# A final norm in two wide products, and a recurrence's halo work one query tile later

### What is the reference?

```python
def rmsnorm(t, w):
    tf = t.astype(jnp.float32)
    tf = tf * lax.rsqrt(jnp.mean(tf * tf, axis=-1, keepdims=True) + EPS)
    return (tf * w.astype(jnp.float32)).astype(t.dtype)
...
def hgrn2(h, w_in, w_out, g_norm, lb):
    proj = h @ w_in
    q = jax.nn.silu(proj[..., :REC_F_DIM].astype(jnp.float32))
    f = lb + (1.0 - lb) * jax.nn.sigmoid(fl)
    kk = 1.0 - f
    logf = jnp.log(f)
...
    def step(state, xs):
        G = jnp.cumsum(gt, axis=2)
        inter = jnp.einsum("bhtk,bhkv->bhtv", qt * jnp.exp(G), state)
...
        new_state = jnp.exp(G_last[:, :, 0, :])[..., None] * state + jnp.einsum(
            "bhsk,bhsv->bhkv", kt * jnp.exp(G_last - G), vt)
        return new_state, inter + intra
...
def reference(x, c, ...):
    for i in range(DEPTH):
...
        x = x + g2 * conv_ffn(h, ffn_w_in[i], ffn_conv_w[i], ffn_conv_b[i], ffn_w_out[i])
    return rmsnorm(x, final_norm_w)
```

### What was edited?

In the recurrence, TensorE's two transposes come after query tiles 2 and 3 in place of 1 and 2, its two updates after tiles 5 and 6 in place of 4 and 5, and VectorE forms the two states after its copies of tiles 5 and 6. In the final norm VectorE multiplies each tile of x by the norm's weight once its square has been taken; after the reciprocal root, two products of 4 tiles each take the place of eight of one tile.

```diff
                 for h in range(H):
                     own_job(R_Q + h, T_RQ + h)
-                    if h in (1, 2):
-                        big("transpose", h - 1)
-                    elif h in (4, 5):
-                        big("update", h - 4)
+                    if h in (2, 3):
+                        big("transpose", h - 2)
+                    elif h in (5, 6):
+                        big("update", h - 5)
...
                     copy_own(rq[:, h], R_Q + h, T_RQ + h)
                     if first:
                         ada.sum_at(dve, st, T_RQ + h)
-                    if h in (4, 5):
-                        new_state(h - 4)
+                    if h in (5, 6):
+                        new_state(h - 5)
...
             def end_dve(dve, st):
+
+                for k in range(KT):
+                    dve.wait_ge(n_out.sq_ready, k + 1)
+                    ins = dve.tensor_scalar(x[:, k, own:], x[:, k, own:], vec[:, C_FINAL + k:C_FINAL + k + 1], None,
+                                            ALU.mult)
+                st.link(ins)
                 dve.wait_ge(n_out.rstd_ready, 1)
-                for k in range(KT):
-                    dve.scalar_tensor_tensor(x[:, k, own:], x[:, k, own:], vec[:, C_FINAL + k:C_FINAL + k + 1],
-                                             rstd[:, 0:BLOCK], ALU.mult, ALU.mult).then_inc(s_yout, 1)
+                rows = rstd[:, 0:BLOCK].unsqueeze(1).to_broadcast([P, KT // 2, BLOCK])
+                for half in range(2):
+                    ks = slice(half * KT // 2, (half + 1) * KT // 2)
+                    dve.tensor_tensor(x[:, ks, own:], x[:, ks, own:], rows, ALU.mult).then_inc(s_yout, 1)
 
             def end_sync(sp):
                 for half in range(2):
                     ks = slice(half * KT // 2, (half + 1) * KT // 2)
-                    sp.wait_ge(s_yout, (half + 1) * KT // 2)
+                    sp.wait_ge(s_yout, half + 1)
                     sp.dma_start(out[:, ks], x[:, ks, own:]).then_inc(s_store, 16)
```

### What does the profiler show before the change?

One profiled execution on the slowest core, in us unless ns is written; L12 is line 12 of the kernel. 1 busy time (PEld: TensorE's weight loads), 2 busy tenths in 40 slices (PEclk: granted clock), 3 DMA queues, 4 the chain that ended last, 5 costly groups with the idle time before them and its releaser, 6 DMA issues.

```text
span 601.5 us, 11676 instructions; the slowest of 8 cores (592.3 to 601.5 us)
## 1 busy us (share of the span) xinstructions
PE 557.5 (93%) x4754; PEld 528.4 (88%) x4754; DVE 419.5 (70%) x772; ACT 274.9 (46%) x538; POOL 24.2 (4%) x22
## 2 busy tenths in 40 slices
PE   8779985999997999999999999899998999999994
PEld 6557863889997999999999999899998999999994
DVE  3754996557867999999997777958976646523323
ACT  4533476346544555555546689822430312211222
POOL 1011110350000000000000000000000000000000
PEclk9799989899997999999999999999999999999998
DMA  8999797961799999999666265999449999999911
GB/s 232 333 328 318 222 276 200 323 195 37 220 332 334 328 317 303 280 311 299 203 192 211 71 179 176 320 325 330 177 166 276 346 319 338 334 314 323 296 56 41
DMA packets 36255, 153.07 MB, mean 254 GB/s; under 512 B 3937, under 2 KB 5473, under 8 KB 30050
## 3 DMA queue, kind: packets, MB, share of 16 engines
q1 hardware_dynamic: 36050, 151.59, 79.1%
q10 hardware_dynamic: 144, 0.66, 0.5%
HBM read 151.70 MB, written 0.52 MB: 253 GB/s over the span
## 4 chain that ended last, share of the span: by engine, by line
PE 52%; DVE 25%; DMA 12%; ACT 6%; issue 3%; SPq 1%; POOL 0%; DVEq 0%; ACTq 0%
PE ps L465 16%; PE ps L474 15%; PE ps L1740 7%; DMA w_raw<-in_w 6%; DVE w_hi_lo L435 6%; PE ps L1745 5%; DMA ada_raw<-in_ada_rows 4%; DVE ada_acc L608 2%; PE ps L538 2%; DVE ada_late_acc L608 2%; PE ps L622 2%; DMA ada_late_raw<-in_ada 1%; ACT w_hi_lo L430 1%; DVE AT L2172 1%; DVE level_x L2153 1%
## 5 line engine op out<-in xcount | busy, mean ns | idle before, releaser
L465 PEld LDWEIGHTS ps<-in_hi_lo,w_hi_lo 128*128 128x128 f32 x1488 | 172.1, 192 | 13.3 <-issue 6.7
L465 PE MATMUL ps<-in_hi_lo,w_hi_lo 128*128 128x234 f32 (+3 forms) x1488 | 176.8, 278 | 7.0 <-DVE w_hi_lo L435 3.2
L435 DVE TENSOR_TENSOR w_hi_lo<-w_raw,w_hi_lo 128x1024 fp32r<-128x1024 f32 x95 | 115.2, 1227 | 29.3 <-ACT w_hi_lo L430 29.0
L430 ACT ACTIVATE w_hi_lo<-w_raw 128x1024 fp32r<-128x1024 f32 x100 | 103.2, 1051 | 31.7 <-DMA w_raw<-in_w 21.1
L474 PE MATMUL ps<-in_full,w_late 128*128 128x130 f32 x848 | 99.9, 275 | 0.0
L474 PEld LDWEIGHTS ps<-in_full,w_late 128*128 128x128 f32 x848 | 97.3, 191 | 0.0
L1802 ACT ACTIVATE ua<-ps,vec 128x232 f32<-128x232 f32 (+1 forms) x44 | 22.0, 500 | 126.0 <-PE ps L474 58.1
L1745 PE MATMUL ps<-g_hi_lo,w_hi_lo 128*128 128x232 f32 x528 | 65.3, 282 | 6.2 <-DVE g_hi_lo L1835 6.2
L1745 PEld LDWEIGHTS ps<-g_hi_lo,w_hi_lo 128*128 128x128 f32 x528 | 63.1, 198 | 7.1 <-issue 7.0
L1845 DVE SCALAR_TENSOR_TENSOR ua<-ps,vec,ua 128x232 f32<-128x232 f32 (+1 forms) x44 | 17.7, 403 | 43.8 <-ACT ua L1802 43.7
L1740 PE MATMUL ps<-g_full,w_late 128*128 128x128 f32 x352 | 42.5, 275 | 0.0
(11 more groups left out here) (199 smaller groups left out, 657.3 us busy)
## 6 DMA issues: line engine op xcount, KB each, us to landing
w_raw<-in_w SPq DMA_DIRECT2D x104, 512.0 KB, 6.1
w_late<-in_w SPq DMA_DIRECT2D x86, 512.0 KB, 9.8
ada_raw<-in_ada_rows SPq DMA_DIRECT2D x20, 1024.0 KB, 13.6
ada_raw<-in_ada SPq DMA_DIRECT2D x16, 1024.0 KB, 8.5
ada_late_raw<-in_ada SPq DMA_DIRECT2D x12, 1024.0 KB, 10.3
x<-in_x_first ACTq DMA_DIRECT2D x1, 640.0 KB, 6.4
x<-in_x_first SPq DMA_DIRECT2D x1, 640.0 KB, 7.8
out<-x SPq DMA_DIRECT2D x2, 256.0 KB, 3.7
```

The costliest lines, as they stand in the source:

```text
L430: act.activation(w_hi[n % W_RING], self.raw(n), ACT.Copy).then_inc(self.hi_ready, 1)
L435: eng.tensor_tensor(w_lo[n % W_RING], self.raw(n), w_hi[n % W_RING].bitcast(F32), ALU.subtract).then_inc(ready, 1)
L465: ins = pe.matmul(ps, a[s][:, k], b[:, k, cut], start=(k == 0 and j == 0), stop=(k == KT - 1 and j == 2))
```

### How long did it take before?

| what | value |
|---|---|
| time, median of 3 runs | 603.7 us (603.3 to 607.25) |
| the profiled execution: its own time | 602.8 us |
| its span on the slowest core (core 0) | 601.5 us |
| spans of the 8 cores | 592.3 to 601.5 us |
| TensorE busy | 557.5 us, 93% |
| VectorE busy | 419.5 us, 70% |
| ScalarE busy | 274.9 us, 46% |
| TensorE busy, 384 to 410 us (query tiles) | 24.33 of 26 us |
| TensorE busy, 470 to 589 us (last ConvFFN) | 118.90 of 119 us |
| TensorE busy, 589 to 601.5 us (final norm, store) | 4.36 of 12.5 us |
| chain that ended last, by engine | PE 52%, DVE 25%, DMA 12%, ACT 6% |

### What did the forecast say?

TensorE was taken to set the pace where the first half of the change acts, VectorE from the gate copies on. Gains of 1.6 + 0.8 = 2.4 us off 603.7 gave 601.3 us, range 599.6 to 603.6.

### Did it help?

Run time stayed within half a per cent, down by 0.41%.

With the change the kernel took 602.1 us (median of 38 runs) beside 604.5 us before (38 runs on the same chips): a ratio of 0.9959, 95% interval 0.9942 to 0.9976, so about 2.5 us or 0.4% faster.

A forecast was written before the change was run, and what follows sets the result against it.

The forecast's parts named there:

- The hole's 1.67 us come off TensorE's path; I keep 1.6: Recurrence, before the first transpose: query tile 2 covers TensorE's 1.67 us wait for the halo operand; 1.6 us gained.
- The Silu is just in time, with nothing to spare: Before level 0: behind sum, update and tile 7's copy, the Silu ends at 408.3; level 0 can start near 408.35.
- What follows moves as a whole: Behind level 0: VectorE paces from the gate copies on; later transfers, issued when buffers come free, move too, keeping 1.6 us.
- The rival: Tile 7's copy: sum and update, 4.8 us together, delay the Silu over 2.4 us beyond the count; time about 604.5 us.
- Two wide products bring the stores forward; I keep 0.8: Final norm: two 512-column products take about 1.3 us, not 2.19; second store issued 0.9 us earlier, first 0.4; 0.8 us gained.

### Why was the prediction right, and two of its terms were not?

**The main cause.** The kernel got 2.5 us faster (0.41%, interval 0.24 to 0.58%), and about four fifths of that come from one hole in TensorE's work. Before, it stood still for 1.1 to 1.9 us, by core, until the halo's operand was ready for the first transpose; now a query tile that had to be computed anyway stands there. With the transposes alone moved one query tile later, the stretch from the last v matmul to the recurrence's first level took 23.5 us, as short as with the whole change (23.6 us), and 25.3 us before. With dummy products in the hole, which filled about 1.1 us of it, the stretch stayed at 25.2 us. With the transposes moved one tile earlier, the hole grew to 2.9 to 3.7 us and the kernel became 0.43% slower (0.16 to 0.7%). The share of four fifths is of means over cores, while the time is that of the slowest core: before, the five cores with spans over 598 us had holes of 1.7 to 1.9 us, the three shorter ones 1.1 to 1.4.

**"The hole's 1.67 us come off TensorE's path; I keep 1.6": mechanism right, size too small.** Three traces have the old order and no dummy work. Their 24 cores took 25.47 us on the mean for that stretch; the 24 cores of three traces with the transposes moved took 23.56, so 1.9 us came off. Twenty of the 24 cores with the hole kept their full clock and took 25.1 us, which makes 1.6 us for the hole itself. On the other four the granted clock fell from 1.00 to 0.50 (2.4 to 1.2 GHz) behind a hole of 1.9 us, and the stretch took 27.1 us; four cores with a hole of the same length kept their clock and took 25.5, so the fall cost 1.7 us where it came. Averaged over all 24, that is 0.3 us which the prediction did not have. None of the 24 cores with the transposes moved, on which 0.1 us of the hole is left at most, shows the fall. The page "TensorE: Matmul & The Clock Gate" of the Trainium skill (Part 1, on the clock gate) says that an idle TensorE is taken to half clock. The traces agree in that the fall comes behind idle time, though with a hole of 1.9 us it hit four of eight cores.

**"The Silu is just in time, with nothing to spare": right on most cores, and on some it was late.** The last query tile's copy now stands behind a conditioning sum (2.60 us) and a state update (2.15 us). With the whole change two of eight cores show the first level waiting for the Silu, 0.8 and 0.2 us; with the transposes alone moved none waits over 0.1 us. Moving the updates and new states brought nothing that the transposes had not brought, and it took the Silu's lead on the first level from 0.5 to 0.3 us. The waits themselves have a second condition that the prediction did not have: VectorE now reaches the first conditioning sum before its transfer has landed on some cores (three of eight with the whole change, none before), and only cores on which it waited 1.2 us or more for it were late.

**"What follows moves as a whole": right where it can be read.** From the first level to the outputs every kernel took 34.8 to 34.9 us, and the last ConvFFN took 114.5 us before and after. The output projection between them took 30.7 us on the mean of 24 cores with the old order and 31.2 with the transposes moved, with 29.5 to 35.3 us from core to core, so a loss of 0.5 us there is neither shown nor excluded. That VectorE sets the pace behind the gate copies, as the prediction said, no run took by itself. The rival, by which the copy of the last query tile would come over 2.4 us late and cost the whole gain, fell: the worst wait was 0.8 us.

**"Two wide products bring the stores forward; I keep 0.8": too large.** The step itself came as said. The products take 1.29 us in place of 2.19, and the second store goes out 0.8 us sooner after the reciprocal root. The section "The TRN2 errata — SBUF-src ops pay a fixed extra latency per instruction" of the page "VectorE: DVE Perf Modes" of the Trainium skill has each operation that reads SBUF pay a fixed extra latency and advises tiles of 512 elements or more; the trace agrees, with 0.65 us for 512 columns against 4 times 0.27, though the operation is not the same one (the wide products multiply once, the eight multiplied twice). What was mis-sized is the step from the second store to the end. The prediction took off 0.1 us for the stores' greater overlap and let the end follow them; the end comes 5.1 us after the second store in place of 4.7, so of 0.8 us there remained 0.5. In the traces the end does not follow the stores' landing, which came 1.3 us earlier. What moved by as much as the end is SyncE's own program: its branch behind the stores was done 0.5 us earlier, with 3.4 us from there to the end in both. Of the 0.8 us, 0.24 went into a longer issue of the second store on SyncE (0.67 us in place of 0.43). No run changed SyncE's program, so this is read from the traces and not shown by an experiment, and what fills the 3.4 us stays open.

The two errors, 0.3 us too little in the recurrence and 0.3 us too much at the end, cancel, and that is luck: 1.9 + 0.5 = 2.4 us by the traces, 2.4 predicted, 2.5 measured (1.4 to 3.5). The time of 602.1 us lies 0.8 above the 601.3 predicted because the kernel before, too, took 604.5 in these runs and not 603.7.

### What carries over to other kernels?

Where an engine that sets the pace waits once for another, look for a piece of its own later work that is already ready, and put it in front of the wait; filler of no use keeps the clock but saves no time. Move only the instruction that waits: here the updates moved with it for nothing, and a chain with 0.5 us of slack lost about half of it. An engine that comes earlier can also run into a transfer that does not. At the end of a kernel, look at what the end follows before counting a store brought forward as a gain: here the stores landed 1.3 us sooner, and the end came 0.5 us sooner, as much as the issuing engine's own program had moved. And when single executions differ by 10 us between cores, compare a stretch between two fixed instructions on all cores: a gain of 1.9 us in 600 is then plain in one trace.

### What did the hardware show that was not expected?

- A short wait of TensorE can cost more than its length. Behind waits of 1.9 us for the halo's operand the granted clock fell to 0.50 on four cores, at a cost of 1.7 us, and stayed at 1.00 on four others with the same wait. In the run with the longest waits, 2.9 to 3.7 us, it fell on all 8, and the stretch grew by 3.8 us where the hole alone had grown by about 1.8.
- A fall of the clock shows in the output projection too, on 19 of the 64 cores of all eight traces. On one of them, in the kernel after, 1.6 us of waiting behind a late transfer were followed by some 7 us at half clock, and the stretch took 5 us more than on most cores.
- Two stores of 256 KB issued 0.6 us apart landed 3.0 to 3.2 us after their issue on core 0; issued 1.1 us apart, one took 2.9 and the other 4.5. Over all cores both had landed 5.0 us after the last Exp in place of 6.3, and the end came only 0.5 us sooner, 3.4 us behind SyncE's branch in either case.
